# Expert stage in the order first prompt tile, sample, second prompt tile, with the choice of picks in a table of steps

## The diff under test

The order becomes: the eight units of tile 0, the eight of the sample, the eight of tile 1. Which part of which unit's choice is done in which step now comes from a table, `ROUTES`; the sample's units are chosen in steps 25 to 40, up to six units ahead of their use, and so indices, exponents and their sums have six buffers instead of two. Tile 1 is the last tile of a layer instead of the sample. Norms, transposes and the first products of the next layer follow the new order, and the columns of the transposed activations are laid out as tile 0, sample, tile 1. `SHIFT2`, a scratch area for the sample's sums, becomes the sample's `HN[2]`.

```diff
-ORDER = [(0, h) for h in range(PH)] + [(1, 0), (1, 1)]\
-    + [x for h in range(PH - 2) for x in ((2, h), (1, h + 2))] + [(2, PH - 2), (2, PH - 1)]
+SEQ_T = (0, 2, 1)
+PLACE = (0, 2, 1)
+ORDER = [(t, h) for t in SEQ_T for h in range(PH)]
...
-ACC = (0, 0, 4)
+ACC = (0, 4, 0)
+COLS = (slice(0, P), slice(P + DEC_SEQ, TOK), slice(P, P + DEC_SEQ))
...
+DEEP = 6
+
+def route_step(unit, part):
+    t, h = ORDER[unit]
+    if t == 0:
+        return 4 * (h - 2) + part
+    if t == 2:
+        return Q_STEP + 3 + 2 * h + part // 2
+    return Q_STEP + 3 + 2 * PH + 4 * h + part
+
+ROUTES = [[(n, part) for n in range(2, UNITS) for part in range(4) if route_step(n, part) == s] for s in range(GROUPS)]
...
-        IDX = sb("IDX", [P, 2, TOPK], U32)
+        IDX = sb("IDX", [P, DEEP, TOPK], U32)
...
-            norm_turn(0, 0, range(2))
-            first_ff(0, slice(0, SEQ))
-            norm_turn(0, 0, [2])
+            norm_turn(0, 0, [0, 2])
+            first_ff(0, slice(0, P + DEC_SEQ))
+            norm_turn(0, 0, [1])
...
-                    if s + 1 == BEGIN_T[1]:
+                    if s + 1 == BEGIN_T[2]:
                         shift(0)
...
-                    if s * GROUP == DONE_T[1]:
-                        shift(1)
...
+                    if s + 1 == BEGIN_T[1]:
+                        swap()
...
-                swap()
+                shift(1)
...
-                    if s == BEGIN_T[1]:
+                    if s == BEGIN_T[2]:
                         add_experts(l, 0)
                         dve.drain().then_inc(x_done.sem, 1)
+                        clear(2)
+                    if s == BEGIN_T[1] - 1:
+                        dve.wait_ge(*sc_ev.at(l, Q_BLOCKS))
                         clear(1)
-                    if s == BEGIN_T[2] - 1:
-                        dve.wait_ge(*sc_ev.at(l, Q_BLOCKS))
-                        clear(2)
-                    if s * GROUP == DONE_T[1] + GROUP:
-                        add_experts(l, 1)
+                    if s == BEGIN_T[1]:
+                        add_experts(l, 2)
                         dve.drain().then_inc(x_done.sem, 1)
-                    if n + 2 < UNITS:
-                        k = 4 * GROUP // PICKS_T[t]
-
-                        late = (0, 0, 2, 3, 4) if n + 2 == PH else range(0, 5 * k, k)
-                        route(l, n + 2, range(late[g], late[g + 1]))
+                    for unit, part in ROUTES[s]:
+                        route(l, unit, [part])
...
-                add_experts(l, 2)
+                add_experts(l, 1)
```

More of the change, by code:

```diff
@@ L90 @@
 N_DG = 8
-ACC = (0, 0, 4)
+ACC = (0, 4, 0)
+COLS = (slice(0, P), slice(P + DEC_SEQ, TOK), slice(P, P + DEC_SEQ))
+COLS2 = (slice(0, P), slice(2 * P, TOKD), slice(P, 2 * P))
 FF_UNITS = ((0, 0), (0, 1), (2, 0), (2, 1), (1, 0), (1, 1))
@@ L193, in build @@
         SHIFT = cut(D_MODEL)
-        SHIFT2 = cut(D_MODEL, at=0)
         W = sb("W", [P, SLOTS, KC, UNIT])
@@ L234, in build @@
         POOL_PARTS = ((POOL_HIST, SEQ, 0), (XQ_S + POOL_HIST, DEC_SEQ, SEQ))
+        POOL_COLS = ((POOL_HIST, COLS[0]), (POOL_HIST + P, COLS[1]), (XQ_S + POOL_HIST, COLS[2]))
         MT = cut(KC, 2 * P, at=0)
@@ L299, in build @@
         IDF = sb("IDF", [P, TOPK])
-        IDX = sb("IDX", [P, 2, TOPK], U32)
+        IDX = sb("IDX", [P, DEEP, TOPK], U32)
         BSM = sb("BSM", [P, TOPK])
-        GEX = sb("GEX", [P, 2, TOPK])
-        GSM = sb("GSM", [P, 2])
+        GEX = sb("GEX", [P, DEEP, TOPK])
+        GSM = sb("GSM", [P, DEEP])
         GRC = sb("GRC", [P, 1])
@@ L414, in build, with nth @@
         stored = landing("stored", 0)
+        def nth(n, t):
+            return n * TILES + (t if n else PLACE[t])
         def turn(h, t):
@@ L599, in _ @@
                     .then_inc(gain_in.sem, 16)
[L600 to L604, removed]
+            for t in SEQ_T:
+                sp.wait_ge(*hn_ready.at(DEPTH, nth(0, t) + 1))
+                if t < 2:
+                    sp.dma_start(y_prompt[0, t * P:(t + 1) * P, :], HN[t]).then_inc(stored.sem, 16)
+                else:
+                    sp.dma_start(y_sample[0], HN[2][0:DEC_SEQ, :]).then_inc(stored.sem, 16)
             sp.wait_ge(stored.sem, 3 * 16)
@@ L696, in gathers @@
                         pool.wait_ge(*uv_free.at(l, PREV[p] + 1))
-                    pool.indirect_dma_start(UV[r], None, table, bass.IndirectOffsetOnAxis(IDX[:, n % 2, j:j + 1], 0))\
+                    pool.indirect_dma_start(UV[r], None, table, bass.IndirectOffsetOnAxis(IDX[:, n % DEEP, j:j + 1], 0))\
                         .then_inc(uv_in[r].sem, 16)
@@ L723, in norm_turn @@
                 for t in tiles:
-                    pe.wait_ge(*hn_ready.at(l, n * TILES + t + 1))
+                    pe.wait_ge(*hn_ready.at(l, nth(n, t) + 1))
                     for a in range(TURNS):
-                        done = (n * TILES + t) * TURNS + a
+                        done = nth(n, t) * TURNS + a
                         if done >= 2:
@@ L747, in qkv @@
                     if t < 2:
-                        i = pe.matmul(bank(n % 2, 0, 3 * HW), HT[:, c, t * P:(t + 1) * P], WQKV[par][:, c, :],
+                        i = pe.matmul(bank(n % 2, 0, 3 * HW), HT[:, c, COLS[t]], WQKV[par][:, c, :],
                                       start=c == 0, stop=c == KC - 1)
@@ L754, in qkv @@
                             i = pe.matmul(bank(n % 2, 0, 3 * HW)[k * CHUNK:(k + 1) * CHUNK],
-                                          HT[:, c, SEQ:SEQ + DEC_SEQ], WQKV[k][:, c, :],
+                                          HT[:, c, COLS[2]], WQKV[k][:, c, :],
                                           start=c == 0, stop=c == KC - 1, skip_group_check=True)
@@ L842, in rest_output @@
                     for c in range(KC):
-                        i = pe.matmul(two(bank(4 + u % 3, t * UNIT, (t + 1) * UNIT)), MT[:, c, t * P:(t + 1) * P],
+                        i = pe.matmul(two(bank(4 + u % 3, t * UNIT, (t + 1) * UNIT)), MT[:, c, (1 - t) * P:(2 - t) * P],
                                       W2[u % 2][:, :, c, :], start=c == 0, stop=c == KC - 1)
@@ L888, in rest_scores @@
                         i = pe.matmul(bank(5 + 2 * (h % 2), (2 * k + t) * P, (2 * k + t + 1) * P),
-                                      QS[:, k, t * P:(t + 1) * P], SKT[:, k, :], start=True, stop=True)
+                                      QS[:, k, (1 - t) * P:(2 - t) * P], SKT[:, k, :], start=True, stop=True)
                 i.then_inc(sc_ps.sem, 1)
@@ L1005, in first_ff @@
                         i.then_inc((ff_ps, w_used[FF_SLOT[0]])[k].sem, 1)
-            norm_turn(0, 0, range(2))
-            first_ff(0, slice(0, SEQ))
-            norm_turn(0, 0, [2])
+            norm_turn(0, 0, [0, 2])
+            first_ff(0, slice(0, P + DEC_SEQ))
+            norm_turn(0, 0, [1])
             for l in range(DEPTH):
                 pe.wait_ge(*nt_ev.at(l, TILES * TURNS))
-                first_ff(l, slice(SEQ, TOK))
+                first_ff(l, slice(P + DEC_SEQ, TOK))
                 def ff(u):
@@ L1053, in _ @@
                         pe.wait_ge(*pl_ev.at(l, c - 1))
-                    for a, n, at in POOL_PARTS:
-                        i = pe.matmul(bank(4 + c % 2, at, at + n), POOLW[:, c, :], SUMS[c][:, a:a + n],
+                    for a, to in POOL_COLS:
+                        i = pe.matmul(bank(4 + c % 2)[:, to], POOLW[:, c, :], SUMS[c][:, a:a + to.stop - to.start],
                                       start=True, stop=True)
@@ L1075, in _ @@
                         n = P if t < 2 else DEC_SEQ
-                        i = pe.transpose(bank(6 + hh % 2, t * P, t * P + n), OALL[0:n, t, hh, :], ident[0:n, 0:n])
+                        i = pe.transpose(bank(6 + hh % 2)[:, COLS[t]], OALL[0:n, t, hh, :], ident[0:n, 0:n])
                     i.then_inc(yt_ps.sem, 1)
@@ L1118, in _ @@
                         if s == BEGIN_T[t]:
-                            pe.wait_ge(*acc_clear.at(l, t + 1))
+                            pe.wait_ge(*acc_clear.at(l, PLACE[t] + 1))
                     if s + AHEAD < CHUNKS:
@@ L1143, in _ @@
                         pe.wait_ge(*x_done.at(l, 2))
-                        norm_turn(l + 1, 0, [0, 1])
+                        norm_turn(l + 1, 0, [0, 2])
                 pe.drain().then_inc(layer_done.sem, 1)
                 if l + 1 < DEPTH:
-                    first_ff(l + 1, slice(0, SEQ))
-                    norm_turn(l + 1, 0, [2])
+                    first_ff(l + 1, slice(0, P + DEC_SEQ))
+                    norm_turn(l + 1, 0, [1])
                 pe.wait_ge(*layer_done.at(l, 4))
@@ L1168, in turned @@
                 for t in tiles:
+                    to = (COLS2 if n else COLS)[t]
                     for a in range(TURNS):
[L1170 to L1173, removed]
+                        act.wait_ge(*nt_ps.at(l, nth(n, t) * TURNS + a + 1))
+                        src = bank(TURN_BANK[n][t] + a).rearrange("p (c k) -> p c k", k=P)
```

(100 more changed lines are left out.)

2 lines of the change are left out of this document (removed).

## The computation

```python
def peer(h, wq, subkeys, u, v):
    ...
    q = (hf @ wq).reshape(n, PEER_HEADS, 2, D_KEY // 2)
    s = jnp.einsum('nhpd,pkd->nhpk', q, subkeys).astype(F32)
    top_s, top_i = lax.top_k(s, PEER_TOPK)
    cand = (top_s[:, :, 0, :, None] + top_s[:, :, 1, None, :]).reshape(n, PEER_HEADS, PEER_TOPK * PEER_TOPK)
    best_s, best_c = lax.top_k(cand, PEER_TOPK)
    i1 = jnp.take_along_axis(top_i[:, :, 0], best_c // PEER_TOPK, axis=-1)
    i2 = jnp.take_along_axis(top_i[:, :, 1], best_c % PEER_TOPK, axis=-1)
    idx = i1 * N_KEYS + i2
    gate = jax.nn.softmax(best_s, axis=-1).astype(h.dtype)
    ...
        act = jax.nn.gelu(jnp.einsum('nd,nhkd->nhk', xb, u[ib]), approximate=False)
        return jnp.einsum('nhk,nhkd->nd', gb * act, v[ib])
```

## Where the time went without the edit

| | |
|---|---|
| Time, median of 3 runs | 2521.17 us (2516.34 to 2525.04) |
| Span of the profiled execution, the only time that its page gives | 2515.4 us |
| TensorE busy | 1900.7 us (76%) |
| VectorE busy | 1588.1 us (63%) |
| ScalarE busy | 677.1 us (27%) |
| Queue of the gathers, share of 16 DMA engines | 65.2%, 677.24 MB |
| Gathers into the rings, median from issue to landing | 14.8 us |
| GB/s in slices 7 to 20 of 40 (63 us each) | 417 417 412 419 419 420 404 415 416 415 413 416 418 317 |
| Chain that ended last: DMA, TensorE, VectorE | 33%, 25%, 12% |

### Profiler output for the unedited kernel

How to read it: one execution, slowest core, us unless ns; L and a number is a source line. 1 busy time by engine, 2 the same in 40 slices (tenths; PEclk the granted TensorE clock), 3 DMA queues, 4 the chain that set the end, 5 groups by cost and what they waited for, 6 DMA issues and landing times.

```text
span 2515.4 us, 31102 instructions
## 1 busy us (share of the span) xinstructions
PE 1900.7 (76%) x10724; PEld 1080.3 (43%) x10724; DVE 1588.1 (63%) x4316; ACT 677.1 (27%) x1675; POOL 778.0 (31%) x831
## 2 busy tenths in 40 slices
PE   7999988888787655555599999899777875555554
PEld 6556876654343211111165568866443441111111
DVE  3644156556767787888636531665666678788886
ACT  2423033332213222222333221333322222222223
POOL 0122022333433344444202110232344434444441
PEclk9999999998888778777799999999899988777777
DMA  6135849999999999999742357699999999999996
GB/s 217 66 119 178 317 191 417 417 412 419 419 420 404 415 416 415 413 416 418 317 155 73 131 191 285 254 417 417 409 419 420 419 410 412 420 415 412 413 411 263
DMA packets 156764, 852.11 MB, mean 339 GB/s; under 512 B 19312, under 2 KB 39280, under 8 KB 72640
## 3 DMA queue, kind: packets, MB, share of 16 engines
q0 software_dynamic: 95280, 677.24, 65.2%
q1 hardware_dynamic: 61328, 172.89, 18.8%
HBM read 843.35 MB, written 6.71 MB: 338 GB/s over the span
## 4 chain that ended last, share of the span: by engine, by line
DMA 33%; PE 25%; DVE 12%; issue 8%; PEld 7%; PEldq 6%; POOL 5%; ACT 3%; DVEq 2%; ACTq 0%; SPq 0%; POOLq 0%
DMA MIX_RINGS<-in_peer_uv_dram,IDX 15%; DMA W<-in_peer_uv_dram,IDX 10%; DMA WQKV_E<-in_peer_uv_dram,IDX 7%; PE ps L748 7%; PEldq L992 5%; PEld ps L816 4%; PE ps L1022 3%; POOL MIX_RINGS L697 3%; PE ps L766 3%; DVE MIX_RINGS L1595 2%; DVEq L1436 2%; PE ps L754 2%; DVE W L1595 1%; POOL W L697 1%; PE ps L776 1%
## 5 line engine op out<-in xcount | busy, mean ns | idle before, releaser
L990 PE MATMUL ps<-MIX_RINGS,GC 64*64 64x512 f32 x3200 | 664.4, 756 | 229.8 <-ACT GC L1219 218.3
L697 POOL DMA_INDIRECT MIX_RINGS<-in_peer_uv_dram,IDX x400 | 430.9, 1077 | 768.2 <-PEq L992 450.4
L990 PE MATMUL ps<-W,GC 64*64 64x512 f32 x1456 | 406.6, 751 | 267.3 <-ACT GC L1219 262.1
L990 PEld LDWEIGHTS ps<-MIX_RINGS,GC 64*64 64x64 f32 x3200 | 158.7, 162 | 535.7 <-issue 284.5
L697 POOL DMA_INDIRECT W<-in_peer_uv_dram,IDX x182 | 200.2, 1100 | 410.9 <-PEq L992 361.7
L1595 DVE CUSTOM_DVE_ANT_0 MIX_RINGS<-MIX_RINGS 128x1024 f32<-128x1024 f32 x224 | 269.0, 1223 | 81.7 <-DMA MIX_RINGS<-in_peer_uv_dram,IDX 75.8
L1595 DVE CUSTOM_DVE_ANT_0 MIX_RINGS<-MIX_RINGS,WQKV_E 128x1024 f32<-128x1024 f32 x176 | 213.2, 1225 | 161.1 <-DMA MIX_RINGS<-in_peer_uv_dram,IDX 155.1
L1219 ACT ACTIVATE GC<-twins,WV 128x64 f32<-128x64 f32 x640 | 170.3, 336 | 533.8 <-DVEq L1608 533.8
L990 PEld LDWEIGHTS ps<-W,GC 64*64 64x64 f32 x1456 | 95.8, 163 | 485.8 <-ACT GC L1219 284.0
L1213 ACT ACTIVATE GV<-AV 128x4 f32<-128x4 f32 x160 | 32.9, 205 | 749.4 <-DVEq L1596 749.3
L1595 DVE CUSTOM_DVE_ANT_0 W<-W,MIX_RINGS 128x1024 f32<-128x1024 f32 x126 | 154.0, 1225 | 40.1 <-DMA W<-in_peer_uv_dram,IDX 31.8
(11 more groups left out here) (276 smaller groups left out, 2789.6 us busy)
## 6 DMA issues: line engine op xcount, KB each, us to landing
W<-in_merge_w_dram SPq DMA_DIRECT2D x40, 1024.0 KB, 5.0
W<-in_merge_w_dram SPq DMA_DIRECT2D x60, 512.0 KB, 14.5
WQKV_E<-in_qkv_w_dram SPq DMA_DIRECT2D x16, 1536.0 KB, 7.4
W<-in_query_w_dram SPq DMA_DIRECT2D x16, 1024.0 KB, 11.7
W<-in_w_in_dram SPq DMA_DIRECT2D x12, 1024.0 KB, 11.6
W<-in_query_w_dram SPq DMA_DIRECT2D x20, 512.0 KB
W<-in_out_w_dram SPq DMA_DIRECT2D x8, 1024.0 KB, 13.7
MIX_RINGS<-in_peer_uv_dram,IDX POOLq DMA_INDIRECT x400, 14.8
```

Source lines behind the costliest of these rows:

```text
L697: pool.indirect_dma_start(UV[r], None, table, bass.IndirectOffsetOnAxis(IDX[:, n % 2, j:j + 1], 0))\
L990: pe.matmul(ps[o:o + CHUNK, n:n + 512], w[r, :], v[r, d * 512:(d + 1) * 512], start=False, stop=False, skip_group_check=True)
```

## Expected

DMA queues were taken to bound the expert stage. About 10 us lost per layer, less 2 lost before, 2 given back and up to 2 saved, left 4 to 5, some 9 us in all: 2530 us, range 2509 to 2546.

## Timing with the edit

The kernel needs nearly the same time, 0.13% more.

The kernel after took 2523.68 us (median of 20 runs, 2520.95 to 2529.34), the kernel before 2521.01 us (20 runs, 2516.34 to 2527.44). The ratio is 1.0013, with a 95% interval of 1.0007 to 1.0019: slower by some 3 us. The profiled execution has a span of 2521.6 us.

A forecast was written before the change was run, and what follows sets the result against it.

The forecast's parts named there:

- A step with two parts takes VectorE 11.0 us: Steps 25 to 40, two parts of the choice of picks each: VectorE takes about 11 us on average.
- The gathers need 10.05 us per step, so sixteen such steps lack 15 us: Steps 25 to 40: four 1 MB picks gather in about 10.05 us against VectorE's 11, lacking about 15 us.
- Adding tile 0's experts lacks 4 us more, and one norm 1.5: On VectorE, adding tile 0's experts in step 32 lacks nearly 4 us more, and one norm 1.5 us.
- Twelve buffers hide perhaps 10 us of 20: Gather buffers hide perhaps 10 us of the 20 us that VectorE lacks, leaving about 10 us lost per layer.
- the other way that the prediction named: Buffers hide VectorE's whole deficit; only shorter tail and smoother later steps remain, ending near 2512 us; chance of faster 0.19.
- About 10 us lost per layer at the change of tile, of which 2 were lost before: Loss left per layer after the buffers hide their share: about 10 us, of which 2 us were lost before.
- The later steps may give back 2 us: Later steps of the expert stage carry one part each, which may give back 2 us per layer.
- The last tile's adds save up to 2 us per layer: End of each layer: a prompt tile's adds replace the sample's four full-width adds and a wait, saving up to 2 us.

## Looking back

### Why the prediction was right in its direction and three times too large

The main cause of the outcome: the gathers lose time at the change from tile 0 to the sample, through VectorE. In step 32, the first of the sample, it adds tile 0's sums and clears the accumulator, as it did before the change, and then does two long parts of the choice of picks (6.0 us) in place of one short one (2.1 us) before it makes the weights of the step. The step takes 19.6 us in place of 14.3. GpSimd waits 14.3 us for a free buffer (11.2 before), and against 421 GB/s the gathers lose 7.6 us in this one window of 40 us, where they lost 2.3 before. The eight steps behind it carry two parts each and take VectorE 11.2 us each, back to back, and cannot make it up. With the weights made before the choice, in steps 32 and 48, the kernel took 2521.2 us (ratio to the kernel before 1.0003), and the loss reappeared behind step 32 (384 and 405 GB/s at 800 to 880 us for 416 and 419); with half of the choice of four units left out in steps 33 to 39 it took 2525.4 us (1.0004), and the dent stayed at 341 GB/s; with both it took 2517.1 us (0.9976), where the kernel after is at 1.0013, and in layer one the stretch of steps 25 to 41 lost 3.4 us, as little as before the change (3.8). In layer two 6.4 us were still lost there (10.5 after, 2.0 before), and what makes up that rest is open. Against these losses (14.3 us more over the two layers) and smaller ones at step 48 (7.3 us) stand a better rate in the late steps (10 us) and shorter ends (about 4 us), and that is why so large a change moved the time by only 0.13%.

Point by point:

- **A step with two parts takes VectorE 11.0 us.** Right. Steps 33 to 40 of the kernel after took 89.2 us in layer one, 11.2 each, without one wait for a gather.
- **The gathers need 10.05 us per step, so sixteen such steps lack 15 us.** This is the step that failed. Outside step 32, the fifteen others of these sixteen steps became longer by only 2.4 us in layer one and 3.8 in layer two; step 32 alone became longer by 5.2 and 5.6 us. Up to about step 38 weights, mostly those of the queries of the other two tiles, are loaded beside the gathers. In the DMA view of the kernel before, steps 25 to 31 (673 to 757 us), by queue (packets, MB, share of 16 engines):

```profile
q0 software_dynamic: 4315, 31.43, 90.0%
q1 hardware_dynamic: 989, 3.79, 11.2%
```

  3.79 MB at the 420 GB/s of that stretch are 9.0 us, 1.3 per step, so that a step there needs 11.3 us of DMA and not 10.05 (these steps took 11.9 us each before and 12.1 after). VectorE at 11.0 us just fits. The kernel after still waited for a gather in step 31 (1.69 us at 751.20), and with some 15 us less VectorE work per layer in steps 25 to 31 the kernel was no faster, at 2526.8 us. A backlog builds up only from step 32 on.
- **Adding tile 0's experts lacks 4 us more, and one norm 1.5.** The adds were sized rightly (2.45 and 1.23 us), but neither they nor the norm are new: the kernel before had the adds in step 32 and the norm in step 35 too. Missed was the order inside the step: adds, clearing and two parts all stand ahead of the weights, and one late set of weights holds back the freeing of the buffers.
- **Twelve buffers hide perhaps 10 us of 20.** Of the right order. In the window of the first dent GpSimd's longest wait for a buffer was 11.2 us before and the rate lost 2.3 us; after, it was 14.3 us and the rate lost 7.6. So some 7 to 9 us of such a wait were hidden (an estimate from these differences) and not the whole of it, and the other way that the prediction named (the buffers hide everything, 2512 us) did not come.
- **About 10 us lost per layer at the change of tile, of which 2 were lost before.** Nearly right as a size, by another way. Counting every window's shortfall against 421 GB/s, the stretch of steps 25 to 41 lost 9.6 us in layer one (3.8 before) and 10.5 in layer two (2.0 before): 5.8 and 8.5 more, for 8 forecast. That the size came out is luck: the sum started from 15 us over sixteen steps that were not lacking, and from adds and a norm that were there before.
- **Left out: a second dent.** Adding the sample's sums moved from the end of the layer into step 48, in the middle of the gathers, where the windows lose 3.0 us (389 GB/s at 920 to 960 us) and 4.3 us (376 at 2200 to 2240). Making the weights of that step before the choice of picks brought both windows to 421 in one kernel, but in the other one with this exchange (the one that took 2517.1 us) they were at 397 and 405.
- **The later steps may give back 2 us.** Too small. The late windows of the kernel before lost 3.5 us in layer one (960 to 1240 us) and 6.8 in layer two (2120 to 2480); after, 0.3, and in layer two nothing but the 4.3 us of the second dent. That is 3.2 and 6.8 us given back, the second dent counted apart. The reason that was given, one part per step, is not it: with two parts in every second step the rate stayed at 421. What is left is the order, without sample units of two heavy steps in a row; no run settled this, and the cause stays open.
- **The last tile's adds save up to 2 us per layer.** Right: from the last dot product to the end 19.2 us in place of 20.9 (16.6 to 19.3 over all runs with the new order). Between the layers 344.3 in place of 346.7 us; that stretch varied from 344.2 to 348.5 us over the runs without an edit in it, so that its 2.4 us are not secured.

By these terms the profiled execution of after is 4.0 + 7.1 us longer in its two stages and about 4 shorter at their ends, and its first gather starts 0.9 us earlier (345.6 us; 347.5 to 349.6 in the edited kernels): 6.2 us longer, where 9 were forecast. The medians of 20 runs each differ by 2.7 us. Single executions of the same kernel spread over 8 to 11 us, so that one trace shows well where time is lost and only roughly how much of it the median keeps.

### What to carry to other kernels

A step's time on the binding engine is measured in the stretch where the change acts, with all that shares the queue there: here 1.3 us of weight loads per step made the difference between "overloaded" and "just fits". In a chain in which one engine's small result frees the buffers of another, that result goes ahead of all work that nobody waits for yet, above all in a step that also has an adding or a clearing to do. And early release pays only if the engine has room in the steps behind it: here each of the two alone gave next to nothing, so test them together before either is judged useless.

### What the runs showed of the hardware

The gathers of 8 KB rows alone, with nothing beside them, kept a steady 420 to 422 GB/s for more than 200 us at a DMA share of 1.01 (1000 to 1240 us of the kernel after), and whoever lets them pause for 7 us does not get this back: after the dent at 760 to 800 us no window of 40 us of that stage passed 422. The Trainium skill, Perfetto Trace Analysis, section Roofline, puts the ceiling of a core's 16 DMA engines at about 435 GB/s when only one core of a pair is active. The traces agree: no window of 40 us in any run's expert stages passed 423.
